# Depthwise convolution as banded products by position phase, with its own rate of hand-out

### What is the reference?

```python
# per batch element: x (4096, 1024); 12 heads of 64; 256 convolution channels
q, k, v, c_val, c_gate = split(x @ w_in)               # 768, 768, 768, 256, 256
q, k = partial_rope(q), partial_rope(k)                # first 16 of 64 dimensions
attn = softmax-weighted sum over dilations 1, 4, 16 of banded attention, radius 64
u = (c_val + b_glu[:256]) * sigmoid(c_gate + b_glu[256:])
u = depthwise_conv(u, conv_w, conv_b)                  # 31 taps, centred, per channel
u = silu(layer_norm(u))                                # over the 256 channels
m = concat([attn, u]) @ w_out
x = layer_norm(alpha * x + m)
h = x @ w_ffn_in; gate, up = split(h)                  # 2816 each
f = (silu(depthwise_conv3(gate)) * up) @ w_ffn_out
out = layer_norm(alpha * x + f)
```

### Which lines change?

Four phases of position (position modulo 4) by 32 channels now share the partitions, in 8 groups of channels. One product with a banded 128x128 weight then applies up to four taps to four phases at once; 9 of them, each over 256 columns, make 1024 positions of 32 channels. To get that layout, u goes to DRAM from the front, in phase order, and is loaded again at chunk 100; the convolution's result goes to DRAM by phase and GpSimd puts each tile of the last part back in order of position. The channel sums are first added up across groups on GpSimd, and one float32 product per 1024 positions gives mean and mean square. The projections get 1.0 of credit a chunk, the convolution 0.36.

```diff
-RATE = 1.17
+RATE = 1.0
...
-    cost = dict(QK=1.73, VV=0.87, TT=0.22, CV=1.73, CM=1.75, CQ=1.75)
+
+    cost = dict(QK=1.73, VV=0.87, TT=0.22, CV=0.98, CM=0.9)
...
-        atoms += [("CV", (2 * tg + cc, part)) for cc in range(2) for part in range(4)] + [("CM", tg), ("CQ", tg)]
+    for x in range(16):
+        atoms += [("CV", (x, 0)), ("CV", (x, 1))]
+        if x % 4 == 1 and x > 1:
+            atoms.append(("CM", x // 4 - 1))
+    atoms.append(("CM", 3))
...
-        if kind == "CQ":
-            later.extend([[1, ("c2", x)], [2, ("c3", x)], [3, ("c4", 2 * x)], [4, ("c4", 2 * x + 1)], [4, ("c5", 2 * x)],
-                          [5, ("c5", 2 * x + 1)], [5, ("c6", 2 * x)], [6, ("c6", 2 * x + 1)]])
+            later.extend([[1, ("c1", x)], [1, ("c2", 2 * x)], [2, ("c2", 2 * x + 1)], [2, ("c3", x)]])
+            for i, n in enumerate((3, 4, 6, 7)):
+                later.extend([[n, ("c4", 4 * x + i)], [n + 1, ("c5", 4 * x + i)], [n + 2, ("c6", 4 * x + i)]])
...
+        if k == 100:
+            say(("ldu", 0))
...
-        credit = min(credit + RATE, 4.0)
+        credit = min(credit + (RATE if atoms and atoms[0][0] in ("QK", "VV", "TT") else 0.36), 2.0)
...
-                    tg, cc = divmod(n, 2)
+                    tg, G = n // 4, 2 * (n % 4) + part
                     if part == 0:
                         wait_turn(e, ("CV", n))
                         if n == 0:
-                            e.wait_ge(c_dg, 62)
-                    for j in range(8 * part, min(31, 8 * part + 8)):
-                        i = e.matmul(bank(turn_bank[("CV", n)]), lhsT=dg[:, cc, j, :], rhs=uTb[:, cc, tg * 512 + 1 + j: tg * 512 + 513 + j],
-                                     start=(j == 0), stop=(j == 30))
-                    if part == 3:
+                            e.wait_ge(c_dg, 8)
+                            e.wait_ge(l_u, 64)
+                    for k in range(9):
+                        i = e.matmul(bank(turn_bank[("CV", n)])[:, part * 256: part * 256 + 256],
+                                     lhsT=dg[:, G, 4 * k:4 * k + 4, :].rearrange("p a b -> p (a b)"),
+                                     rhs=uP[:, G, tg * 256 + k: tg * 256 + k + 256], start=(k == 0), stop=(k == 8))
+                    if part == 1:
                         i.then_inc(b_cv, 1)
                 elif kind == "CM":
...
-                    e.wait_ge(b_cva, 2 * x + 2)
-                    for cc in range(2):
-                        i = e.matmul(bank(turn_bank[("CM", x)]), lhsT=onesf[:], rhs=cva[(2 * x + cc) % 4][:], start=(cc == 0), stop=(cc == 1))
-                    i.then_inc(b_mean, 1)
-                elif kind == "CQ":
-                    wait_turn(e, ("CQ", x))
-                    e.wait_ge(b_sq, 2 * x + 2)
-                    for cc in range(2):
-                        i = e.matmul(bank(turn_bank[("CQ", x)]), lhsT=onesf[:], rhs=sq[cc][:], start=(cc == 0), stop=(cc == 1))
-                    i.then_inc(b_msq, 1)
+                    e.wait_ge(b_ac, 8 * x + 8)
+                    e.matmul(bank(turn_bank[("CM", x)]), lhsT=onesf[:], rhs=sm[:], start=True, stop=True).then_inc(b_mean, 1)
 
...
-                        e.scalar_tensor_tensor(out=uTb[:, cc, 16 + g * 512: 16 + (g + 1) * 512], in0=bank(7), scalar=pp[:, 68 + cc:69 + cc],
-                                               in1=sgt[n % 2][:], op0=ALU.add, op1=ALU.mult).then_inc(a_u, 1)
+                        if g >= 2 and cc == 0:
+                            e.wait_ge(l_ust[g % 2], 32 * (g // 2))
+                        e.scalar_tensor_tensor(out=ust[g % 2][:, cc], in0=bank(7).rearrange("p (m q) -> p q m", q=4),
+                                               scalar=pp[:, GL + cc:GL + cc + 1], in1=sgt[n % 2][:].rearrange("p (m q) -> p q m", q=4),
+                                               op0=ALU.add, op1=ALU.mult).then_inc(a_u, 1)
...
                 elif kind == "c2":
-                    e.wait_ge(b_msq, x + 1)
-                    e.wait_ge(b_m2, x + 1)
-                    if x:
-                        e.wait_ge(b_nx, 6 * x)
-                    e.tensor_tensor(out=rstd[:], in0=bank(turn_bank[("CQ", x)]), in1=m2[:], op=ALU.subtract).then_inc(b_var, 1)
-                    for cc in range(2):
-                        e.tensor_tensor(out=cn[cc][:], in0=cva[(2 * x + cc) % 4][:], in1=bank(turn_bank[("CM", x)]),
-                                        op=ALU.subtract).then_inc(b_n1, 1)
+                    tg, half = divmod(x, 2)
+                    b = turn_bank[("CM", tg)] * 512
+                    if half == 0:
+                        e.wait_ge(b_m2, tg + 1)
+                        if tg:
+                            e.wait_ge(b_nx, 16 * tg)
+                        e.tensor_tensor(out=rstd[:], in0=ps[:, b + 256:b + 512], in1=m2[:], op=ALU.subtract).then_inc(b_var, 1)
+                    for n in (4 * tg + 2 * half, 4 * tg + 2 * half + 1):
+                        c_ = cva[n % 6][:].rearrange("p (h m) -> p h m", h=2)
+                        e.tensor_tensor(out=c_, in0=c_, in1=AP(ps, b, [[4096, 128], [0, 2], [1, 256]]), op=ALU.subtract).then_inc(b_n1, 1)
...
+            for G in range(8):
+                e.tensor_tensor(out=dg[:, G], in0=AP(cmask, 0, [[32, 128], [0, 36], [1, 32]]),
+                                in1=AP(wt, 36 * G, [[WTW, 128], [1, 36], [0, 32]]), op=ALU.mult).then_inc(c_dg, 1)
...
+                elif kind == "cs":
+                    tg, gp = divmod(x, 4)
+                    base = 8 * tg
+                    e.wait_ge(b_cva, 2 * x + 2)
+                    e.wait_ge(b_sq, 2 * x + 2)
+                    if gp == 1:
+                        if tg:
+                            e.wait_ge(b_ac, base)
+                        e.tensor_tensor(out=ac[:, 0], in0=cva[(x - 1) % 6][:], in1=cva[x % 6][:], op=ALU.add).then_inc(b_ac, 1)
+                        e.tensor_tensor(out=ac[:, 1], in0=sq[(x - 1) % 2][:], in1=sq[x % 2][:], op=ALU.add).then_inc(b_ac, 1)
+                    else:
+                        e.wait_ge(b_ac, base + 2 * gp - 2)
+                        e.tensor_tensor(out=ac[:, 0], in0=ac[:, 0], in1=cva[x % 6][:], op=ALU.add).then_inc(b_ac, 1)
+                        e.tensor_tensor(out=ac[:, 1], in0=ac[:, 1], in1=sq[x % 2][:], op=ALU.add).then_inc(b_ac, 1)
+                    if gp == 3:
+                        if tg:
+                            e.wait_ge(b_mean, tg)
+                        e.wait_ge(b_ac, base + 6)
+                        for i in range(2):
+                            e.tensor_tensor(out=sm[:, i * 256:i * 256 + 256], in0=ac[:, i, 0:256], in1=ac[:, i, 256:512],
+                                            op=ALU.add).then_inc(b_ac, 1)
...
+            def by_position(j):
+
+                g, k = divmod(j, 4)
+                e.wait_ge(l_mxc[g % 2], 32 * (g // 2 + 1))
+                if j >= 3:
+                    e.wait_ge(d_mf, ring[("A", (j - 3, 1))] + 1)
+                e.tensor_copy(out=mx[j % 3][:, 6:8, :].rearrange("p c (m q) -> p c m q", q=4),
+                              in_=mxc[g % 2][:, :, :, 32 * k:32 * k + 32].rearrange("p c q m -> p c m q")).then_inc(d_pm, 1)
+
+            by_position(0)
+            by_position(1)
...
-                    e.dma_start(out=mixTd.ap()[6 + x % 2, :, (x // 2) * 512:(x // 2 + 1) * 512], in_=co[x % 2][:]).then_inc(l_cost[x % 2], 16)
+                    for h in range(2):
+                        cc, c0 = divmod(32 * (2 * (x % 4) + h), 128)
+                        dst = mixCd.ap()[cc, c0:c0 + 32, :, (x // 4) * 256:(x // 4) * 256 + 256].rearrange("c q m -> q c m")
+                        e.dma_start(out=dst, in_=co[x % 2][:, h * 256:h * 256 + 256]).then_inc(l_cost[x % 2], 16)
+                elif kind == "ldu":
+                    for q in range(4):
+                        src = AP(uD, 1024 * q, [[4096, 32], [32 * 4096, 8], [1, 1024]])
+                        e.dma_start(out=uP[32 * q:32 * q + 32, :, 4:1028], in_=src).then_inc(l_u, 16)
...
+    wt = np.zeros((4, 32, 8, 9, 4), np.float32)
+    for p in range(4):
+        for k in range(9):
+            for q in range(4):
+                j = 4 * (k - 4) + p - q + 15
+                if 0 <= j < 31:
+                    wt[p, :, :, k, q] = cw[j].reshape(8, 32).T
```

More of the change, by code:

```diff
@@ L22 @@
 INVF = [float(v) for v in np.power(np.float32(500000.0), -np.arange(8, dtype=np.float32) / np.float32(8)).astype(np.float32)]
-PPW = 160
+CB, CG, CBE, GL, FW, FB, PPW = 0, 8, 16, 24, 28, 94, 116
+WTW = 8 * 9 * 4
 def AP(t, off, dims):
@@ L93, in may @@
             return False
-        if kind == "CV" and ("tt", 95) not in said:
-            return False
-        if kind == "CM" and (("cv", 2 * x + 1) not in said or (x and ("c6", 2 * x - 1) not in said)):
+        if kind == "CV" and x[1] == 0:
+            n = x[0]
+            if ("tt", 95) not in said or (n >= 2 and ("cs", n - 2 if (n - 2) % 4 else n - 1) not in said):
+                return False
+            if n >= 6 and ("c4", n - 6) not in said:
```

(85 more changed lines are left out.)

102 lines of the change are left out of this document (48 added, 54 removed).

### What does the profiler show before the change?

How to read it: one execution, slowest core, us unless ns; L and a number is a source line. 1 busy time by engine, 2 the same in 40 slices (tenths; PEclk the granted TensorE clock), 3 DMA queues, 4 the chain that set the end, 5 groups by cost and what they waited for, 6 DMA issues and landing times.

```text
span 2164.7 us, 43718 instructions; the slowest of 8 cores (2128.0 to 2164.7 us)
## 1 busy us (share of the span) xinstructions
PE 1923.5 (89%) x15296; PEld 1150.0 (53%) x15296; DVE 1146.9 (53%) x2089; ACT 868.6 (40%) x1245; POOL 424.8 (20%) x745
## 2 busy tenths in 40 slices
PE   5898799698998998883599999999999999999996
PEld 3454466365664655462255555555546555565562
DVE  4454456266654554452365564755646656465552
ACT  3332355365656776672133232332323323233230
POOL 9200310503113040402301202102021020210202
PEclk9999999799999999975699999999999999999998
DMA  8873885955936253236753553535535345353441
GB/s 191 203 208 101 220 163 170 127 168 136 194 105 118 63 69 113 57 68 127 192 165 126 175 174 122 177 131 168 183 122 174 134 158 193 113 177 117 149 141 59
DMA packets 240295, 311.24 MB, mean 144 GB/s; under 512 B 140752, under 2 KB 177744, under 8 KB 238416
## 3 DMA queue, kind: packets, MB, share of 16 engines
q1 hardware_dynamic: 170032, 249.70, 37.6%
q0 software_dynamic: 70048, 58.73, 14.2%
HBM read 261.19 MB, written 83.89 MB: 159 GB/s over the span
## 4 chain that ended last, share of the span: by engine, by line
PE 68%; DVE 9%; issue 8%; ACT 6%; DMA 5%; SPq 2%; POOL 1%; DVEq 0%; ACTq 0%; POOLq 0%
PE ps L718 14%; PE ps L701 10%; PE ps L707 10%; PE ps L484 8%; PE ps L579 5%; PE ps L679 5%; PE ps L636 4%; PE ps L619 2%; PE ps L491 2%; DVE d_tt L1082 2%; DVE d_aT L1041 2%; DVE d_y L1063 2%; PE ps L603 2%; DMA d_mx<-mixTd 2%; PE ps L615 2%
## 5 line engine op out<-in xcount | busy, mean ns | idle before, releaser
L707 PE MATMUL ps<-d_x1T,d_wb 128*128 128x512 bf16 x1408 | 336.0, 380 | 27.1 <-DVE d_aT L1041 27.1
L701 PE MATMUL ps<-d_x1T,d_wb 128*128 128x258 bf16 x2816 | 346.0, 274 | 1.3 <-POOL d_x1T L1207 1.3
L857 ACT ACTIVATE d_tt<-ps,s_pp 128x512 f32<-128x512 f32 x176 | 136.8, 777 | 499.6 <-PE ps L701 499.6
L701 PEld LDWEIGHTS ps<-d_x1T,d_wb 128*128 128x128 bf16 x2816 | 275.2, 98 | 73.2 <-issue 1.5
L718 PE MATMUL ps<-d_wfo_b,d_aT 128*128 128x512 bf16 x1408 | 305.2, 379 | 0.0
L1155 POOL TENSOR_TENSOR c_pw<-c_pw,s_m 128x768 bf16<-128x768 bf16 x72 | 121.5, 1701 | 690.0 <-ACT c_pw L779 689.8
L1082 DVE SCALAR_TENSOR_TENSOR d_tt<-ps,s_pp,d_tt 128x512 f32<-128x512 f32 x176 | 131.9, 749 | 193.5 <-ACT d_tt L857 193.5
L718 PEld LDWEIGHTS ps<-d_wfo_b,d_aT 128*128 128x128 bf16 x1408 | 137.7, 98 | 166.2
L707 PEld LDWEIGHTS ps<-d_x1T,d_wb 128*128 128x128 bf16 x1408 | 131.2, 97 | 171.4 <-issue 34.8
L992 DVE TENSOR_TENSOR c_pt<-c_pt,s_m 128x1024 bf16<-128x1024 bf16 (+1 forms) x192 | 127.9, 666 | 146.9 <-ACT c_pt L779 145.7
L579 PE MATMUL ps<-c_qt,c_kt 64*128 64x64 bf16 (+3 forms) x1992 | 174.0, 229 | 21.2 <-ACT c_pt L779 14.9
(11 more groups left out here) (129 smaller groups left out, 2538.1 us busy)
## 6 DMA issues: line engine op xcount, KB each, us to landing
d_wb<-wfis SPq DMA_DIRECT2D x176, 512.0 KB, 4.4
a_xf<-x SPq DMA_DIRECT2D x32, 512.0 KB, 5.9
p_xs<-xTd SPq DMA_DIRECT2D x64, 256.0 KB, 4.6
d_xr<-x SPq DMA_DIRECT2D x32, 512.0 KB, 7.1
x1d<-d_y POOLq DMA_DIRECT2D x32, 512.0 KB, 5.8
d_x1r<-x1d SPq DMA_DIRECT2D x32, 512.0 KB, 4.0
out<-d_y POOLq DMA_DIRECT2D x32, 512.0 KB, 3.9
wfis<-w_fi POOLq DMA_DIRECT2D x44, 256.0 KB, 8.3
```

What stands on the lines that cost most here:

```text
L701: i = e.matmul(bank(2 * (n % 2) + half, 258), lhsT=w[:, dc, 0:128], rhs=x1Ts[:, dc, half * 256: half * 256 + 258], start=(dc == 0), stop=( ...
L707: i = e.matmul(bank(4 + n % 2), lhsT=w[:, dc, 128:256], rhs=x1Ts[:, dc, 1:513], start=(dc == 0), stop=(dc == 7))
L857: e.activation(out=tt_[n % 3][:], in_=AP(ps, (n % 2) * 1024 + 1, [[4096, 128], [512, 2], [1, 256]]), func=AF.Identity, scale=pp[:, 72 + c ...
```

### How fast was the old version?

| profiled execution, slowest core | |
|---|---|
| its time / its span | 2166.22 us / 2164.7 us |
| TensorE busy, whole span | 1923.5 us (89%) |
| 240 to 992 us: TensorE / VectorE / ScalarE / GpSimd busy | 662.1 / 403.9 / 466.7 / 168.1 us of 752 |
| 992 to 1020 us: TensorE busy | 0.16 us of 28, granted clock 0.50 |
| 1180 us to the end: TensorE busy | 942.6 us of 984.7, granted clock 0.99 |
| ScalarE, exponentials of the scores | 192 x 989 ns (wide) and 96 x 809 ns |
| diagonal products of the convolution | 496, from 628 to 917 us |

### Did it help?

New time over old: 1.0031, so close to no change.

The kernel became slightly slower: the ratio to the kernel before is 1.0031, with a 95% interval of 1.0018 to 1.0044; the medians are 2168.9 and 2162.39 us. I had expected 2114 us. The profiled execution after took 2167.42 us, its slowest core 2165.9 us.

The account below looks back on a forecast made before the run. TensorE was taken to bound the fused stretch up to 925 us; with less work there, ScalarE and the round trip would pace the later chunks. A 53 us gain there, less 5 us at the entry, gave 2114 us, between 2078 and 2150.

Parts of the forecast that it names:

- The work removed from TensorE: Convolution and its sums: 288 products for 496, 4 sums for 32 records; about 36 + 4 us left, some 115 us less.
- The projections would take 30 us more: Fused part: projections at 1.0 in place of 1.17 a chunk spread from 142 to about 166 chunks, 418 us.
- The other 122 chunks at 2.3 us each, 281 us: Fused part after the projections: little on TensorE, so ScalarE and the score-exponential round trip set the pace, 2.3 us a chunk.
- The entry was charged 5 us for the reordering: Entry to last part: GpSimd's reordering stands behind 11.6 us of weight issues and two more loads; 5 us charged.
- The front, with u's detour through DRAM, "should hide": Front: u's detour through DRAM was expected to hide behind other work, with no time charged.
- The clock near half and 2.9 us a chunk, my strongest way to lose: Last 122 chunks: low clock, engines delaying each other in normalisation; entry 10 us more; 2185 us; slower overall 0.07.
- -53 in the fused part: Stretch from 240 to 992 us, projections and convolution beside score chunks: 699 in place of 752 us.

### Why was the prediction wrong?

The main cause of the measured outcome, a time that did not fall (ratio 1.0031): beside the convolution it was no longer TensorE's products that set the pace of the score chunks (scores and their exponential, 288 in all), once they were light, but the normalisation of the convolution's result on ScalarE, VectorE and GpSimd, which the change did not lighten. With the convolution handed out at the projections' rate, so that its products ended early, a chunk took 3.3 us while only the normalisation was left beside it, as long as with the products, and 1.93 us when that had ended too. So 96 us less busy time of TensorE in the convolution and its sums came back as 21.6 us, and other parts of the change spent them. The 21.6 us are measured: with the projections handed out at 1.0 and the old diagonal convolution, the last stretch (first convolution to last attention result) took 336.4 us; with the banded one 314.8. The slower hand-out of the projections cost 8.5 us on balance in the fused part (projections and last stretch), the front (up to the first product with the second set of projection weights) 12.1 us, the entry to the last part (to the first product of the gated MLP) 6.3.

- *The work removed from TensorE: counted rightly, its length too low.* 288 products for 496 and 4 sums for 16 in the program. I had put what was left at 40 us; it was 60.7 of the 156.7 before, at a clock that fell from 0.95 to 0.73 in that stretch.
- *The projections would take 30 us more: right.* They went from 411.8 to 440.9 us for 166 chunks in place of 142, so a chunk added there costs 29.1 / 24 = 1.2 us.
- *The other 122 chunks at 2.3 us each, 281 us: the step that failed, and the largest error.* They were 124, and took 314.8 us, 2.54 each. I took one rate for chunks with nothing beside them and for chunks with a light convolution, and put the normalisation beside the latter at nothing, though ScalarE's part of it alone is 69 us before and 64 after. Even the 28 chunks of before from which I read that rate (925 to 992 us) were not all bare, as the normalisation ran on to 940 us there. The kernel whose convolution ended early gives the bare pace, 1.93 us: 124 chunks are 239 us, and the convolution with its normalisation adds some 75 us, although TensorE has room. Of those, 14.5 go with the silu, its 48 operations in ScalarE's queue and the waits in front of them: left out, the stretch took 300.3 us. The products account for perhaps 11, an estimate from what a second set of them added (325.8 us). The other 50 or so have to be the rest of the normalisation. An estimate says the same: behind the last product of the changed kernel 11 chunks with only the last quarter of the normalisation took 39 us, 18 over the bare pace, and four such quarters are 72. Which of its operations it is, on ScalarE, VectorE or GpSimd, stays open.
- *Why little could be won there.* At the bare pace the 149 chunks of the old last stretch would take 288 us, and they took 360.5: the whole convolution, 157 us of TensorE's busy time and the normalisation, cost 73 us there. Much of TensorE's part ran in time that the chunks left free. The normalisation seems to have become dearer with the change: behind the last product of the old kernel 9 or 10 chunks with its last eighth took 23 us, 4 to 6 over the bare pace, which by the same estimate makes 30 to 45 in all, against 72. ScalarE's wait for VectorE in front of the silu, 2.1 us before and 23.7 after, points the same way; no run tried it by itself.
- *The entry was charged 5 us for the reordering: right in size.* The first output product came 11.7 us later after the last attention result (38.3 in place of 26.6), the first product of the gated MLP 6.3 us later. Without the reordering both were back (25.8 us, and 83.3 in place of 89.1 to the MLP). I had named two causes, a place behind GpSimd's weight issues and two more loads. By the trace it was the loads: GpSimd's copy waited 22.7 us for one, long after the weight issues were over.
- *The front, with u's detour through DRAM, "should hide", a term put at nothing: it failed, by 12.1 us.* What failed was not the new layout of u or its stores, but the eight products that make the banded weights: one addition on VectorE was held for 17.88 us beside them. With the same products three tiles apart, the front ended at 212.4 in place of 223.4 us and the kernel took 2154.48 us, ratio 0.9984 (0.9971 to 0.9997): without this one loss the change would have been a gain of some 0.2%. The Trainium skill, "SBUF — State Buffer", section "SBUF: two separate sides", says that a VectorE operation with two SBUF inputs and GpSimd take a shared pair of ports as an exclusive lock. This trace agrees: both inputs of the held addition lie in SBUF, and it ended 0.16 us after the eighth product.
- *The clock near half and 2.9 us a chunk, my strongest way to lose, did not come.* The clock did fall, to 0.73, and a chunk took 2.54 us; but with the products doubled the clock rose to 0.83 and the stretch became 11 us longer, not shorter, so the low clock alone was not the cost. The other half of that way to lose, a longer chain of the normalisation in which the three engines hold each other up, is what the runs bear out, at a smaller price than I gave it.

In sum: forecast -53 in the fused part and +5 at the entry; measured -16.6, +6.3, and +12.1 in the front, which is 1.8 us more by the stages and 6.5 by the measured medians.

### What carries over to other kernels?

Before pricing a cut on the busiest engine, find what the loop costs with that work gone, and with what stays beside it gone too: here a chunk cost 289 / 116 = 2.5 us with the whole old convolution, 1.93 with neither products nor normalisation, but 3.3 with the new normalisation alone, handed out fast. The whole prize was some 0.6 us a chunk, and the part of it that the normalisation takes is out of reach of any saving on TensorE. List what stays beside the work removed, above all operations in the queue of the engine that then sets the pace, and what they wait for there; and when a change hands set-up to GpSimd, look at which VectorE operations run beside it in a part that is on the path from the start.

### What did the runs show of the hardware?

How GpSimd holds VectorE off depends on its operation. In the kernel before, GpSimd made the diagonal weights with 62 one-input products in a row, 36.2 us, and the same rotation ran through them almost unhindered: all six in that time took 0.29 to 0.30 us on the slowest core, and the longest on any core 0.68. From the timeline of before:

```profile
23.70 9.43 POOL L1144 TENSOR_SCALAR u_dg<-s_ident,s_pp 128x128 bf16<-128x128 bf16 x16
...
27.99 0.29 DVE L934 TENSOR_TENSOR p_qk<-p_ra,p_rb 128x128 bf16<-128x128 f32 x1
...
32.36 0.30 DVE L934 TENSOR_TENSOR p_qk<-p_ra,p_rb 128x128 bf16<-128x128 f32 x1
```

Beside eight two-input products, 16.7 us in a row, it was held until the last had ended, not until the first. The Trainium skill, "SBUF — State Buffer", section "SBUF: two separate sides", speaks there of any GpSimd operation that reads SBUF, and of one whole instruction. Here the measurements differ on both, and they decide. That the number of inputs makes the difference is not shown: the two kinds of product also differ in length (0.59 and 2.1 us) and type, and on the slowest core the held addition had begun 1.0 us before the first two-input product, beside one-input copies on GpSimd. Such a hold shows in the fused part of the kernel after too, where a mask on VectorE stands beside two masks on GpSimd and takes 4.27 us; eight such masks of the last stretch took 1.49 us in the mean, the shortest 0.55:

```profile
876.84 4.27 DVE L1021 TENSOR_TENSOR c_pw<-c_pw,s_m 128x768 bf16<-128x768 bf16 x1
...
877.42 3.26 POOL L1195 TENSOR_TENSOR c_pw<-c_pw,s_m 128x768 bf16<-128x768 bf16 x2
```

The clock has two levels, 1.2 and 2.4 GHz; the granted clock of a stretch is their mean as a share of 2.4. In the stretch of the convolution it stood lower where TensorE had less to do: 0.97 at 275.2 us busy of 306, 0.83 at 197.6 of 244, 0.73 at 172.5 of 231. The busy share alone does not give it: without the silu it was 0.74 at 173.1 of 216. So a part of the saving on TensorE came back as longer products: those of 256 columns took 357 ns in the mean, the shortest 269 and the longest 421.
